# The first mixers' output product as seven block products over both token halves

**Trace summary.** The page is one execution under the profiler, slowest core; times in us unless marked ns, Lnnn a source line. Parts: engine busy times, 40 slices in busy tenths (PEclk is TensorE's granted clock), DMA queues, the critical chain, the costliest instruction groups (busy, mean ns, idle before and its releaser), DMA issues.

```text
span 3248.4 us, 32378 instructions
## 1 busy us (share of the span) xinstructions
PE 3134.3 (96%) x12306; PEld 1923.9 (59%) x12306; DVE 1816.2 (56%) x2558; ACT 775.6 (24%) x1304; POOL 1121.9 (35%) x855
## 2 busy tenths in 40 slices
PE   8989998999999999998999999999999999999997
PEld 3446463874444444587744454544554588888886
DVE  2387876742444344476733745654124655577876
ACT  3333334321111111000122343403212344410002
POOL 0010030003334333455611000153014698865555
PEclk9999999999999999999999999999999999999998
DMA  4211102142222122465312212202112233366652
GB/s 139 65 52 40 41 29 65 53 169 65 78 91 91 62 97 84 156 239 198 139 58 74 65 52 65 66 26 91 65 39 91 104 136 141 120 223 250 226 192 88
DMA packets 206121, 334.88 MB, mean 103 GB/s; under 512 B 10128, under 2 KB 123280, under 8 KB 205200
## 3 DMA queue, kind: packets, MB, share of 16 engines
q1 hardware_dynamic: 205968, 332.81, 29.6%
HBM read 268.55 MB, written 64.23 MB: 102 GB/s over the span
## 4 chain that ended last, share of the span: by engine, by line
PE 83%; DVE 10%; POOL 3%; ACT 2%; issue 1%; DMA 1%; DVEq 0%; SPq 0%; POOLq 0%; ACTq 0%
PE psum L1891 16%; PE psum L3698 15%; PE psum L181 10%; PE psum L3452 7%; PE psum L402 7%; PE psum L2511 7%; PE psum L1936 3%; PE psum L4259 3%; DVE arena L1337 2%; DVE arena L1335 2%; PE psum L3469 1%; PE psum L555 1%; PE psum L4236 1%; PE psum L4197 1%; PE psum L1942 1%
## 5 line engine op out<-in xcount | busy, mean ns | idle before, releaser
L3698 PE MATMUL psum<-arena 128*128 128x256 f32 x2660 | 582.5, 382 | 14.5 <-DVE arena L3744 7.0
L3698 PEld LDWEIGHTS psum<-arena 128*128 128x128 f32 x2660 | 508.7, 192 | 87.4 <-issue 9.2
L1891 PE MATMUL psum<-arena 128*128 128x512 f32 x1232 | 530.1, 592 | 1.9 <-DVE arena L2269 1.9
L1891 PEld LDWEIGHTS psum<-arena 128*128 128x128 f32 x1232 | 233.7, 190 | 296.6 <-issue 291.5
L402 PE MATMUL psum<-arena 128*128 128x512 f32 x768 | 337.1, 598 | 4.9 <-DVE arena L1193 4.9
L181 PE MATMUL psum<-arena 128*128 128x512 f32 x768 | 332.4, 592 | 1.5 <-ACT arena L4429 1.5
L2191 DVE TENSOR_TENSOR arena<-arena,psum 128x512 f32<-128x512 f32 x176 | 116.9, 685 | 295.3 <-PE psum L1891 154.8
L402 PEld LDWEIGHTS psum<-arena 128*128 128x128 f32 x768 | 146.5, 192 | 188.8 <-issue 187.0
L3452 PE MATMUL psum<-arena 128*128 128x256 f32 x1080 | 246.0, 381 | 10.1 <-ACT small_sb L3489 4.0
L181 PEld LDWEIGHTS psum<-arena 128*128 128x128 f32 x768 | 145.8, 190 | 182.1 <-issue 180.6
L2511 PE MATMUL psum<-arena 128*128 128x512 f32 x576 | 250.9, 594 | 0.0
(11 more groups left out here) (546 smaller groups left out, 4418.1 us busy)
## 6 DMA issues: line engine op xcount, KB each, us to landing
arena<-w_in SPq DMA_DIRECT2D x42, 1024.0 KB, 5.3
arena<-mlp_w SPq DMA_DIRECT2D x72, 512.0 KB, 7.1
arena<-w_ffn_down SPq DMA_DIRECT2D x36, 512.0 KB, 6.8
arena<-mlp_w SPq DMA_DIRECT2D x8, 2048.0 KB, 8.7
mlp_hidden_T<-arena SPq DMA_DIRECT2D x32, 512.0 KB, 2.6
arena<-mlp_hidden_T SPq DMA_DIRECT2D x16, 1024.0 KB, 5.6
arena<-w_out SPq DMA_DIRECT2D x12, 1024.0 KB, 5.2
mlp_hidden_B<-arena SPq DMA_DIRECT2D x24, 512.0 KB, 2.7
```

The lines of the kernel that those rows point to most:

```text
L1891: mm = nc.tensor.matmul(ps, left, right, start=(k == 0), stop=(k == 3))
L3698: mm = self.env.nc.tensor.matmul(ps[:, 256 * r:256 * r + 256], left[:, s, r * P:(r + 1) * P], right[:, s, :], start=(first and s == 0 and ...
```

**Starting point.**

| what | us |
|---|---|
| median of 3 runs | 3246.91 |
| lowest, highest | 3241.03, 3248.35 |
| the profiled execution: its time | 3250.28 |
| its span, first to last instruction | 3248.4 |
| TensorE busy in it | 3134.3 (96%) |
| VectorE, GpSimd, ScalarE busy | 1816.2, 1121.9, 775.6 |
| the output product and its first statistics product | 710.14 to 820.87 |

**Computes.**

```python
        h = h + jnp.concatenate([o_a, o_b, o_c, o_d], axis=-1) @ w_out[i]
        hn = rms_norm(h, norm_ffn_g[i])
        gate = causal_depthwise_conv(hn @ w_ffn_gate[i], ffn_conv_w[i])
        h = h + (jax.nn.silu(gate) * (hn @ w_ffn_up[i])) @ w_ffn_down[i]
```

**Modification.** The two products become one of seven block products over both halves, in three phases, and each of the four weight units is loaded once. Phase 1: products 2 and 4 of the four units. Phase 2: products 5, 1 and 7. Phase 3: products 3 and 6, with `sum_squares(0)` behind unit 0. The product now uses the FFN's ring of eight PSUM banks. GpSimd makes D21, N1, N3 and five weight sums for each unit ahead of the squares; VectorE makes N2 and D12 between phases 1 and 2 and adds each result to one or two quarters of `h`. `scale(0)` stands on VectorE between products 3 and 6 of unit 1. The squares' waits name the product that completes each tile.

```diff
-        mix = [plan.product(dr["w_out"], 4, KD) for h in range(2)]
...
-        tiles = Tiles(env, ring.made, ring.taken, ring.count(), before_ring)
+        mix = plan.product(dr["w_out"], 4, KD)
+        plan.count -= 8
+        plan.skipped = 4
+        mix_a = lambda j, k, h: half_of(env, O0, 4 * j + k, h)
+        mix_new = {name: [env.words(a, k * HALF, HALF) for k in range(4)] for name, a in (("D21", 12), ("N1", 8), ("N2", 28))}
+        mix_right = {1: lambda k: mix_new["N1"][k], 2: lambda k: mix_a(0, k, 0), 3: lambda k: mix_a(0, k, 1), 4: lambda k: mix_new["D21"][k],
+                     5: lambda k: mix_a(1, k, 1), 6: lambda k: mix_new["N2"][k], 7: lambda k: mix_a(1, k, 0)}
...
+        last_into = ((7, 4), (3, 6))
...
+        tiles = Tiles(env, ring.made, ring.taken, ring.count())
@@ tensor
-            def mixed(pe, k):
-                if k == 4:
+            def mixed(m, n):
+                ps = tiles.open(pe, "mix", n, m)
+                if n == 0 and m == 5:
                     pe.wait_ge(mixers["rw_out"], 4)
+                if m in BLOCK_SUMS:
+                    p_sum.wait(pe, "m", m, n)
+                for k in range(4):
+                    if n == 0 and m in (1, 4, 7):
+                        p_sum.wait(pe, "m", {1: "N1", 4: "D21", 7: "N3"}[m], k)
+                    elif n == 0 and m in (3, 6):
+                        hidden.wait(pe, "m", {3: "D12", 6: "N2"}[m], k)
...
+                    mm = nc.tensor.matmul(ps, left, mix_right[m](k), start=(k == 0), stop=(k == 3))
+                tiles.close(mm)
...
-            finish(mix[0].steps(pe, lambda k: half_of(env, O0, k, 0)))
-            for i in mix[1].steps(pe, lambda k: half_of(env, O0, k, 1), mixed):
-                if i == 0:
+            for n in range(4):
+                mixed(2, n)
+                mixed(4, n)
+            for n in range(4):
+                for m in (5, 1, 7):
+                    mixed(m, n)
+            for n in range(4):
+                mixed(3, n)
+                mixed(6, n)
+                if n == 0:
                     sum_squares(0)
@@ sync
-            mix[0].load(sp, 2, 0)
-            mix[0].load(sp, 3, 0)
-            mix[1].loads(sp)
+            mix.load(sp, 2, 0)
+            mix.load(sp, 3, 0)
...
                 if v < 2:
-                    sp.wait_ge(unit_done, 2 * (plan.units - SLOTS + v + 1))
+                    tiles.wait(sp, "mix", v, 6)
@@ scalar
-                    mix[n].wait_taken(act, i)
+                    tiles.wait_taken(act, "mix", i // 2, last_into[n][i % 2])
@@ vector
+            def mixed(m, n):
+                y11, y12, y21, y22 = [y(2 * n + i, h) for i in range(2) for h in range(2)]
+                parts = {2: ((y21, ALU.add), (y22, ALU.subtract)), 6: ((y22, ALU.add),), 5: ((y11, ALU.subtract), (y12, ALU.add)),
+                         1: ((y11, ALU.add), (y22, ALU.add)), 7: ((y11, ALU.add),), 3: ((y12, ALU.add), (y22, ALU.add)),
+                         4: ((y11, ALU.add), (y21, ALU.add))}
...
-            for i in range(8):
-                add(mix[0], i, 0)
-            add(mix[1], 0, 1)
-            scale(0)
-            for i in range(1, 8):
-                add(mix[1], i, 1)
+            for n in range(4):
+                mixed(2, n)
+                mixed(4, n)
+            dve.wait_ge(mixers["ln_out"], 8)
+            for k in range(4):
+                hidden.mark(v_.tensor_tensor(mix_new["N2"][k], mix_a(0, k, 0), mix_a(0, k, 1), ALU.add), "m", "N2", k)
+                hidden.wait(dve, "m", "N2", k)
+                hidden.mark(v_.tensor_tensor(mix_a(0, k, 1), mix_a(0, k, 1), mix_a(1, k, 1), ALU.subtract), "m", "D12", k)
+            for n in range(4):
+                for m in (5, 1, 7):
+                    mixed(m, n)
+            for n in range(4):
+                mixed(3, n)
+                if n == 1:
+                    scale(0)
+                mixed(6, n)
@@ gpsimd
                 if v >= 2:
                     tiles.wait(pool, *last_of(v - 2))
+                else:
+                    tiles.wait(pool, "mix", 3, 7)
...
+            def mix_sums(m, n):
+                pool.wait_ge(plan.w_in[n], 16)
+                p_sum.mark(sum_of_blocks(g_, "up", mix_raw(n), 4, mix_sum(m, n), BLOCK_SUMS[m]), "m", m, n)
...
+            pool.wait_ge(mixers["dn_out"], 4)
+            pool.wait_ge(mixers["ln_out"], 8)
+            pool.wait_ge(mixers["rw_out"], 2)
+            ring.wait(pool, "V", 3, 1)
+            for k in range(4):
+                p_sum.mark(g_.tensor_tensor(mix_new["D21"][k], mix_a(1, k, 0), mix_a(0, k, 0), ALU.subtract), "m", "D21", k)
+            pool.wait_ge(mixers["mem_out"], 32)
+            for n in range(3):
+                mix_sums(2, n)
+            pool.wait_ge(mixers["rw_out"], 4)
+            for k in range(4):
+                p_sum.mark(g_.tensor_tensor(mix_new["N1"][k], mix_a(0, k, 0), mix_a(1, k, 1), ALU.add), "m", "N1", k)
+                p_sum.wait(pool, "m", "D21", k)
+                p_sum.mark(g_.tensor_tensor(mix_a(1, k, 0), mix_a(1, k, 0), mix_a(1, k, 1), ALU.add), "m", "N3", k)
+            mix_sums(2, 3)
+            for n in range(4):
+                for m in (5, 1, 7):
+                    mix_sums(m, n)
+            for n in range(4):
+                mix_sums(6, n)
             add_sq(0, range(8))
```

More of the change, by code:

```diff
@@ L1743, in rest_of_first_block @@
                     ring.wait_free, before_load)
-        mix = [plan.product(dr["w_out"], 4, KD) for h in range(2)]
-        def before_ring(pe, b):
-            if b in plan.banks:
-                plan.wait_free(pe, plan.banks.index(b))
-        tiles = Tiles(env, ring.made, ring.taken, ring.count(), before_ring)
+        mix = plan.product(dr["w_out"], 4, KD)
[5 more added lines that the diff above has]
+                     5: lambda k: mix_a(1, k, 1), 6: lambda k: mix_new["N2"][k], 7: lambda k: mix_a(1, k, 0)}
+        in_blocks = lambda ap: ap.rearrange("p (k m) -> p k m", k=4)
+        mix_sum = lambda m, n: in_blocks(env.words({2: 14, 6: 26, 5: 10, 1: 36, 7: 38}[m], n * HALF, HALF))
+        mix_raw = lambda n: plan.slot(mix.unit(n, 0))
+        last_into = ((7, 4), (3, 6))
+        mix_pool = [("m", "D21", k) for k in range(4)] + [("m", 2, n) for n in range(3)]
+        mix_pool += [("m", name, k) for k in range(4) for name in ("N1", "N3")] + [("m", 2, 3)]
+        mix_pool += [("m", m, n) for n in range(4) for m in (5, 1, 7)] + [("m", 6, n) for n in range(4)]
+        mix_dve = [("m", name, k) for k in range(4) for name in ("N2", "D12")]
+        tiles = Tiles(env, ring.made, ring.taken, ring.count())
         strassen_units = [unit for unit in sequence if unit[0] in order_of]
@@ L1762, in rest_of_first_block @@
         residual_out, residual_in = (mixers["lora_in"], 64), [(mixers["mats_in"], 48), (mixers["mem_out"], 32)]
-        LATE_TILE = tiles.count() + 2 * 11 * 7 + 3
+        LATE_TILE = tiles.count() + 28 + 2 * 11 * 7 + 3
         after = Tiles(env, ring.made, ring.taken, LATE_TILE)
@@ L1831, in blocks_in_order @@
         def blocks_in_order():
-            order = [("x", n, k) for k in range(4) for n in ("N2", "D12")]
+            order = mix_dve + [("x", n, k) for k in range(4) for n in ("N2", "D12")]
             order += [(n, g, j) for g in range(10) for n in ("conv", "mul") for j in range(2)]
@@ L1850, in rest_of_first_block @@
         hidden.set_order(blocks_in_order())
-        order = [("x", "D21", k) for k in range(4)] + [("x", n, k) for k in range(4) for n in ("N1", "N3")]
+        order = mix_pool + [("x", "D21", k) for k in range(4)] + [("x", n, k) for k in range(4) for n in ("N1", "N3")]
         for g in PAIRS:
@@ L1869, in sum_squares @@
                 tiles.close(nc.tensor.matmul(tiles.open(pe, "stat", n), env.const["ones"], acc(n), start=True, stop=True))
-            def mixed(pe, k):
-                if k == 4:
+            def mixed(m, n):
+                ps = tiles.open(pe, "mix", n, m)
+                if n == 0 and m == 5:
                     pe.wait_ge(mixers["rw_out"], 4)
+                if m in BLOCK_SUMS:
[5 more added lines that the diff above has]
+                        hidden.wait(pe, "m", {3: "D12", 6: "N2"}[m], k)
+                    if m in BLOCK_SUMS:
+                        left = mix_sum(m, n)[:, k, :]
+                    else:
+                        j = 0 if m == 3 else 1
+                        left = mix_raw(n)[:, 4 * j + k, j * P:(j + 1) * P]
+                    mm = nc.tensor.matmul(ps, left, mix_right[m](k), start=(k == 0), stop=(k == 3))
+                tiles.close(mm)
             def strassen(unit, m):
@@ L1984, in _ @@
         def _(sp):
-            mix[0].load(sp, 0, 0)
-            mix[0].load(sp, 1, 0)
+            mix.load(sp, 0, 0)
+            mix.load(sp, 1, 0)
             sp.wait_ge(mixers["dn_out"], 4)
@@ L2184, in scale @@
                     tiles.release(dve, "root", n)
-            def add(product, i, h):
-                product.wait_done(dve, i)
```

(12 more changed lines are left out.)

**Outcome.** The kernel needs nearly the same time, 0.2% more.

| | before | after |
|---|---|---|
| median, us (12 runs each) | 3245.43 | 3250.52 |
| lowest to highest | 3241.03 to 3249.65 | 3247.75 to 3258.45 |
| the profiled execution: time, span | 3250.28, 3248.4 | 3250.33, 3248.4 |

The ratio is 1.002, 95% interval 1.0011 to 1.0028: 3.6 to 9.1 us slower; its middle lies on the edge of the 0.2% (6.5 us) that the prediction takes as the least difference to be told from none. The forecast was 3249.4 in a range of 3239 to 3254.

The account below looks back on a forecast made before the run. The prediction took TensorE, busy for 96% of the span, as the bound. Its terms, -13.7 (matmuls) + 12.9 (waiting for GpSimd) + 3.3 (clock) = +2.5 us, put on the median of 3246.91, gave 3249.4 us, range 3239 to 3254.

Parts of the forecast that it names:

- L292: Column sums of `sum_squares(1)` on TensorE: wait for GpSimd's last square, run at 823.5 after 12.9 us idle.
- Matmuls: TensorE's output product: 128 matmuls become 112, 16 x 0.858 = 13.7 us less.
- Both early phases without a wait: Phases 1 and 2, 710.14 to 778.8: TensorE never waits; the tightest sum, group 3's, has 2.0 us to spare.
- `scale(0)` among the sums: VectorE's `scale(0)` collides with four of GpSimd's five gate 0 sums, 1.68 us a pair; it ends at 804.1.
- The exclusive lock: VectorE and GpSimd's shared ports blocking fully: 1.90 us a pair, four pairs 0.9 more, sum +3.4 instead of +2.5.
- N2 and D12 between the first two phases: VectorE's eight operations beside GpSimd's sums: eight pairs at some 1.68 us, ending near 752, at no cost.
- eight banks: PSUM holds products 5, 1 and 7 of group 0 until N2 and D12 end; otherwise up to 11 us lost.
- Clock: TensorE at half clock after idling before L292: 3.3 us more, bounds nothing to 5.4.
- Sum: -13.7 (matmuls) + 12.9 (waiting for GpSimd) + 3.3 (clock) = +2.5 us.
- upper end of +4.6: The slow end of the forecast's own case: -0.8 + 5.4, the clock loss at its upper bound.
- the full gain: Rival: L292 is not late, so all 13.7 us of saved matmuls show, 3233 us; chance 0.09.
- The rival of VectorE's PSUM adds disturbing GpSimd: GpSimd's operations cost 1.68 us beside VectorE's adds, group 3's sum comes late: +7.6 us, 3254.5; chance 0.08.

Follow-up runs that it names:

- w1_late: The changed kernel with GpSimd's five weight sums for up 0 moved behind squares 5 to 7 of half 1; ratio to the kernel before 0.9987.
- warm: The changed kernel with 14 useless matmuls in TensorE's idle time before L292; ratio to the kernel before 0.9997.
- m6_first: The changed kernel with VectorE taking product 6 of group 1 ahead of `scale(0)` instead of behind it; ratio to the kernel before 1.0004.
- squares_m4: squares_first with gate 0's product 4 ahead of L292, its copy ahead of the root, all four D21 ahead of squares 2 to 7; ratio to before 0.9968.
- squares_first: The changed kernel with `scale(0)` behind product 6 of group 0 and GpSimd's squares 2 to 7 queued earlier; ratio to the kernel before 0.9974.
- one_wait: The changed kernel with GpSimd waiting for each weight unit once, not before each of its five sums; one execution, 3259.24 us.

**Why the prediction was right.**

It named L292 as what counts and GpSimd's queue as what sets it, and the experiments carry both: w1_late moves L292 by the length of one block of that queue, and the stage moves with it.

- **Matmuls**: -13.7 us forecast, 110.7 - 97.0 = 13.7 measured. Both early phases without a wait: right, the product's records are unbroken.
- **`scale(0)` among the sums**: 9.4 and 8.0 us by 1.68 for a pair; 9.43 and 8.03 measured. The exclusive lock that the Trainium skill states ("SBUF — State Buffer", section "SBUF: two separate sides") would by my estimate have made the five sums 1.23 + 4 x 1.90 = 8.8 us. The measurement decides for the cheaper collision here.
- **N2 and D12 between the first two phases**: right in price, wrong in mechanism. I had eight pairs at 1.68 us each. In fact the first N2 took 9.91 us and the other seven operations 0.69 each. They ended 43.5 us behind the first matmul, where I had "near 752", which is 42. That eight banks covered this too is luck as far as the prediction goes.
- **L292**: 823.5 - 710.1 = 113.4 after the first matmul forecast, 113.06 measured; idle time 12.9 and 12.47.
- **Clock**: 3.3 us forecast. Measured 3.7 by taking it away (warm). The term was a little small because the half clock lasted until about 826, 7.6 us behind the restart and not 4.9 as in the earlier trace rows. Why is open. L292's one-column matmuls came first here, but so they did in m6_first, where the half clock ended after 5.3 us. All eight records of L292 and most of the product ran at 1.2 GHz.
- **Sum**: +2.5 forecast for the stage, +2.5 and +2.7 measured. The time was 3250.52 against 3249.4; I had 0.77 on within 0.2% and 0.09 on slower, and the median moved 5.1 us, the ratio 6.5. Two series of ratios near 1.002 say that 0.09 for the slower side was low, since a forecast of +2.5 with an upper end of +4.6 and the scatter of runs leaves more there. That the time itself came within 1.1 us of the forecast is in part luck: its base, 3246.91 from three runs, lay 1.5 us above the median of twelve, and the kernel lost 5.1 where I had 2.5.
- **Rivals**: the full gain was not there in this order, but most of it is there in squares_m4 (-11.4); as this rival's condition says, it needed the squares to come sooner. The rival of VectorE's PSUM adds disturbing GpSimd is out: N1 and N3, eight operations beside such adds, went from 712.93 to 722.74, 1.23 us each, and the 17 sums behind them took 20.87, also 1.23 each.

**What to carry to other kernels.**

When work is taken from the busiest engine, find the next thing it waits for and follow that item through every queue it passes: here 13.7 us of saved matmuls became 12.5 us of waiting for one in-order queue. A shorter way there costs nothing but order: put what the bound engine will ask for next ahead of what it asks for later, and put ready work of the bound engine ahead of its wait. Price an idle time on TensorE with what the clock takes afterwards too; 3.0 us here for 2.69 us of idling, 3.7 for 12.47.

**What the runs showed of the hardware that I had not expected.**

- **A short idle time lowers the clock as well.** 2.69 us before L292 brought the granted clock to 0.54 and 0.50 in squares_first, and filling it brought 3.0 us. In squares_m4 waits of 1.29 and 2.21 us close together were followed by 0.50 as well. In the kernel before, 2.39 us of idling before 1598.60 left it at 1.00. So the length of a single idle time does not decide it here; what else does, no run separates:

```profile
1598.60 3.72 PE L3698 MATMUL psum<-arena 128*128 128x256 f32 x16 [2.39 <-POOL arena L3724]
...
1595.00:1600.00 5.00, 2.61 (x12) 1.98 (x11) 5.00 (x4) 0.00 (x0) 4.92 (x4) 1.00 0.00 0
1600.00:1605.00 5.00, 5.00 (x29) 4.50 (x28) 2.84 (x6) 0.00 (x0) 3.10 (x4) 1.00 0.00 0
```

- **VectorE can be shut out for as long as GpSimd's queue lasts.** The first N2 took 9.91 us beside undisturbed sums (9.92 in one_wait), until GpSimd ran out of work, while `scale(0)` alternated with GpSimd, and so did the FFN's N2 and D12 where they met it, at about 1.7 us each. What decides between the two is open. It cost nothing here, since eight PSUM banks held the products; on the path that bounds the kernel it could cost what is left of GpSimd's queue, which no run shows.
